# Sixteen gate tiles meet the last 320 tokens inside the prompt's attention A, and VectorE adds the near bias

## What was changed

The first 16 tiles of gate A are multiplied in the projection with the first 768 tokens only, and only these are given the sigmoid and stored. The split last 320 tokens (the last 256 of the prompt and the 64 of the sample) stay in SBUF, and the prompt's attention loads the weights of these 16 tiles again, splits them and multiplies them in 256 steps that stand between its units: 36 before the first logits, 3 or 4 in each unit, 6 at the end. Their sums are stored without a sigmoid, and the merge applies it to the last 320 tokens of all 16 tiles. In the prompt's attention the near bias isn't split and multiplied any more: VectorE takes the logits out of PSUM in pieces and adds the near table (now the whole bias, not its difference from the far value) or the far value. The transposed probabilities have two PSUM banks instead of three and one SBUF slot instead of two, the products with the values one bank instead of two.

```diff
+EARLY = 768
+LATE = T - EARLY
+LATE_GATES = 16
...
-            (QB + 6 * P, 2, "copy", 5), (QB + 8 * P, 2, "copy", None), (GA, 3, "sigmoid", None),
-            (GA + 3 * P, 2, "sigmoid", 6), (GA + 5 * P, 5, "sigmoid", None),
-            (GA + 10 * P, 2, "sigmoid", 7), (GA + 12 * P, 6, "sigmoid", None),
-            ("sample keys", 0), (GA + 18 * P, 1, "sigmoid", None), ("sample keys", 1), (GA + 19 * P, 2, "sigmoid", None),
+            (QB + 6 * P, 2, "copy", 5), (QB + 8 * P, 2, "copy", None), (GA, 1, "early", None),
+            (GA + P, 2, "early", 6), (GA + 3 * P, 4, "early", None),
+            (GA + 7 * P, 2, "early", 7), (GA + 9 * P, 6, "early", None),
+            ("sample keys", 0), (GA + 15 * P, 1, "early", None), ("sample keys", 1), (GA + 16 * P, 1, "sigmoid", None),
             ("sample keys", 2),
-            (GA + 21 * P, 2, "sigmoid", NB), (GA + 23 * P, 8, "sigmoid", None), "bias line", (GA + 31 * P, 1, "sigmoid", None),
+            (GA + 17 * P, 2, "sigmoid", NB), (GA + 19 * P, 8, "sigmoid", None), "bias line", (GA + 27 * P, 5, "sigmoid", None),
             "turn the sample", (ZA, NB, "silu", None), (ZB, NB, "silu", None)]
+    chunks_of = {"copy": TCH, "sigmoid": TCH, "early": TCH[:2], "silu": TCH}
...
-                for c, (t0, w) in enumerate(TCH):
+                for c, (t0, w) in enumerate(chunks_of[kind]):
...
-                act.dma_start(rows(row0), spill[0:m, slot, :]).then_inc(spilled[slot], 16)
+                act.dma_start(rows(row0)[:, 0:t0 + w], spill[0:m, slot, 0:t0 + w]).then_inc(spilled[slot], 16)
...
-                            for c, (t0, w) in enumerate(TCH):
-                                last = pe.matmul(ps[0:m, 3 * slot + c, 0:w], w_[:, q, kq, 0:m], h_[:, k, t0:t0 + w],
+                            for c, (t0, w) in enumerate(chunks_of[kind]):
+                                tokens = h_[0][:, k, t0:t0 + w] if t0 < EARLY else h_[1][:, k, :]
+                                last = pe.matmul(ps[0:m, 3 * slot + c, 0:w], w_[:, q, kq, 0:m], tokens,
...
+class LateGates:
+    def __init__(self, nc, s, ctx, tag, first, points, w_in):
+        self.s, self.first, self.w_in = s, first, w_in
+        self.steps_before = [sum(points[:p]) for p in range(len(points) + 1)]
+        self.tiles = self.steps_before[-1] // KT
+        assert self.steps_before[-1] == self.tiles * KT and max(points) <= 12
+        self.spill = ctx.enter_context(nc.sbuf_tensor(f"gate_{tag}", [P, 2, LATE], F32))
+        self.w_loaded = semaphores(nc, ctx, *[f"late_w_in{q}_{tag}" for q in range(QUARTERS)])
+        self.w_hi_made, self.w_lo_made, self.w_used, self.acc_out = semaphores(
+            nc, ctx, *[f"late_{x}_{tag}" for x in ("w_hi", "w_lo", "w_used", "acc_out")])
+        self.stored = semaphores(nc, ctx, f"late_stored0_{tag}", f"late_stored1_{tag}")
+    def quarters(self, p, ahead):
+        return range(*(min(4 * self.tiles, self.steps_before[x] // 4 + ahead) if x >= 0 else 0 for x in (p - 1, p)))
+    def load(self, sp, p):
+        for n in self.quarters(p, 7):
+            t, q = divmod(n, QUARTERS)
+            if t:
+                sp.wait_ge(self.w_lo_made, n - 3)
+            col = GA + (self.first + t) * P
+            src = self.w_in[0, q * KQ * P:(q + 1) * KQ * P, col:col + P]
+            sp.dma_start(self.s.w_raw[:, q, :, :], src.rearrange("(k p) c -> p k c", p=P)).then_inc(self.w_loaded[q], 16)
+    def split_hi(self, act, p):
+        for n in self.quarters(p, 4):
+            t, q = divmod(n, QUARTERS)
+            if t:
+                act.wait_ge(self.w_used, n - 3)
+            act.wait_ge(self.w_loaded[q], 16 * (t + 1))
+            act.copy(self.s.w_hi[:, q, :, :], self.s.w_raw[:, q, :, :]).then_inc(self.w_hi_made, 1)
+    def split_lo(self, pool, p):
+        for n in self.quarters(p, 4):
+            q = n % QUARTERS
+            pool.wait_ge(self.w_hi_made, n + 1)
+            pool.tensor_tensor(self.s.w_lo[:, q, :, :], self.s.w_raw[:, q, :, :], self.s.w_hi[:, q, :, :].bitcast(F32),
+                               ALU.subtract).then_inc(self.w_lo_made, 1)
+    def multiply(self, pe, p):
+        for step in range(self.steps_before[p], self.steps_before[p + 1]):
+            t, k = divmod(step, KT)
+            q, kq = divmod(k, KQ)
+            if k == 0 and t >= 2:
+                pe.wait_ge(self.acc_out, t - 1)
+            if kq == 0:
+                pe.wait_ge(self.w_lo_made, t * QUARTERS + q + 1)
+            for w_, h_ in ((self.s.w_hi, self.s.h_hi[1]), (self.s.w_hi, self.s.h_lo[1]), (self.s.w_lo, self.s.h_hi[1])):
+                last = pe.matmul(self.s.ps[:, 6 + t % 2, 0:LATE], w_[:, q, kq, :], h_[:, k, :],
+                                 start=k == 0 and w_ is self.s.w_hi and h_ is self.s.h_hi[1],
+                                 stop=k == KT - 1 and w_ is self.s.w_lo)
+            if kq == KQ - 1:
+                last.then_inc(self.w_used, 1)
+    def store(self, act, p):
+        for t in range(self.steps_before[p - 1] // KT if p else 0, self.steps_before[p] // KT):
+            act.wait_ge(self.w_used, QUARTERS * (t + 1))
+            if t >= 2:
+                act.wait_ge(self.stored[t % 2], 16 * (t // 2))
+            act.copy(self.spill[:, t % 2, :], self.s.ps[:, 6 + t % 2, 0:LATE]).then_inc(self.acc_out, 1)
+            act.wait_ge(self.acc_out, t + 1)
+            row = GA + (self.first + t) * P
+            act.dma_start(self.s.pT[row:row + P, EARLY:T], self.spill[:, t % 2, :]).then_inc(self.stored[t % 2], 16)
+    def finish(self, act):
+        for slot in range(2):
+            act.wait_ge(self.stored[slot], 16 * ((self.tiles + 1 - slot) // 2))
...
+def attend_prompt(nc, s, values, rel_bias, w_in, first_gate, gate_tiles):
...
+    AHEAD = RING - 1
+    START = 3
+    points = [12] * START + spread(gate_tiles * KT - 12 * START - 6, len(units)) + [6]
+    def pieces(n, c0, w):
+        n0 = max(0, width[units[n][0]] - NEAR)
+        cut = min(max(n0, c0), c0 + w)
+        return [x for x in ((c0, cut - c0, False), (cut, c0 + w - cut, True)) if x[1]]
...
+            gates.load(sp, 0)
+            load_keys(0)
+            load_q(0)
+            for part, heads in enumerate(table_parts):
+                sp.dma_start(near[:, heads, :], shifted_lines(s, heads.start, P, 1, PER, NEAR)).then_inc(table_in[part], 16)
+            sp.dma_start(far[:, :], rel_bias[N_BUCKETS // 2 - 1, 0:H_A].partition_broadcast(P),
+                         allow_slow_non_contiguous=True).then_inc(far_in, 16)
+            load_keys(1)
+            sp.dma_start(v_raw[:, :, :], values.rearrange("(b p) k d -> p b (k d)", p=P)).then_inc(v_in, 16)
+            load_z(0)
+            load_z(1)
+            for p in range(1, START):
+                gates.load(sp, p)
+            load_q(1)
+            for n in range(len(units)):
+                b, u = units[n]
+                gates.load(sp, START + n)
+                if u == 5 and b + 2 < NB:
+                    load_q(b + 2)
+                if u == 1 and 1 <= b < NB - 1:
+                    load_mask(b + 1)
+                if n % PER == 0 and n >= 2 * PER:
+                    g = n // PER - 2
+                    store_u(g)
+                    load_z(g + 2)
+            for g in range(groups - 2, groups):
+                store_u(g)
+            for k in range(2):
+                sp.wait_ge(u_stored[k], 16 * (groups // 2))
...
+            for p in range(START):
+                gates.split_lo(pool, p)
+            for n in range(len(units)):
+                if n == 0:
+                    scale(0)
+                if n in values_at:
+                    values_lo(values_at.index(n))
+                scale(n + 1)
+                gates.split_lo(pool, START + n)
...
+            gates.split_hi(act, 0)
+            keys_hi(0)
+            q_hi_of(0)
+            gates.split_hi(act, 1)
+            keys_hi(1)
+            gates.split_hi(act, 2)
+            gates.store(act, 2)
+            for n in range(AHEAD):
+                exps(n)
+            act.wait_ge(v_in, 16)
+            act.copy(v_hi[:, :, :], v_raw[:, :, :]).then_inc(v_hi_made, 1)
+            for n in range(len(units)):
+                b, u = units[n]
+                gates.store(act, START + n)
+                gates.split_hi(act, START + n)
+                if u == 3 and b + 1 < NB:
+                    q_hi_of(b + 1)
+                turned_hi(n)
+                if n + AHEAD < len(units):
+                    exps(n + AHEAD)
+            gates.store(act, START + len(units))
+            gates.split_hi(act, START + len(units))
+            gates.store(act, START + len(units) + 1)
+            gates.finish(act)
...
+            def take_logits(n):
+                u, made = units[n][1], 0
+                if n >= RING:
+                    dve.wait_ge(turned, first_bank[n - RING + 1])
+                if n in (0, PER):
+                    dve.wait_ge(table_in[n // PER], 16)
+                for j, (c0, w) in enumerate(chunks(n)):
```

(76 more changed lines are left out.)

226 lines of the change are left out of this document (added).

## What the kernel has to compute

```python
h = rmsnorm(x, norm_g)
qa, ka, va, qi, wi, ki, za, qb, kb, vb, zb, ga, gb = split(einsum('btd,dp->btp', h, w_in))
# attention A: each query attends to the top 256 keys of its indexer's score, 8 heads of 128, 2 key heads
logits = einsum('btkgd,btjkd->btkgj', qa, k_sel) * 128 ** -0.5
bias = bias_a[t5_bucket(key_pos - query_pos)]      # far keys share one bucket
p = softmax(where(valid, logits + bias, NEG))
oa = einsum('btkgj,btjkd->btkgd', p, v_sel)
# merge
ya = einsum('btc,cd->btd', oa * silu(za), w_br_a)
yb = einsum('btc,cd->btd', ob * silu(zb), w_br_b)
y = x + einsum('btd,de->bte', sigmoid(ga) * ya + sigmoid(gb) * yb, w_out)
```

## Baseline

| what | before |
|---|---|
| median of 3 runs | 3,428.65 us |
| time of the profiled execution (its span) | 3,430.3 us |
| TensorE matmul busy | 3,196.8 us (93%), 18,207 instructions |
| VectorE busy | 1,325.4 us (39%) |
| ScalarE busy | 852.5 us (25%) |
| GpSimd busy | 882.6 us (26%) |

### One profiled run, no edit

How to read it: one execution, slowest core, us unless ns; L and a number is a source line. 1 busy time by engine, 2 the same in 40 slices (tenths; PEclk the granted TensorE clock), 3 DMA queues, 4 the chain that set the end, 5 groups by cost and what they waited for, 6 DMA issues and landing times. The chain is left out here.

```text
span 3430.3 us, 48118 instructions
## 1 busy us (share of the span) xinstructions
PE 3196.8 (93%) x18207; PEld 3024.1 (88%) x18221; DVE 1325.4 (39%) x2169; ACT 852.5 (25%) x1761; POOL 882.6 (26%) x652
## 2 busy tenths in 40 slices
PE   5999999999999999999999996975777999989997
PEld 5999999999999999999999995764567999978875
DVE  5000543537264650497000006754994112120411
ACT  4111121222221211311111114543553111031422
POOL 1222212121212122122122113422552222133453
PEclk7999999999999999999999997986998999999999
DMA  4223223222223222122542214233424333262442
GB/s 143 68 74 82 73 63 79 60 78 65 75 60 84 57 78 79 54 65 74 96 111 79 83 59 117 64 93 78 78 54 147 121 104 121 67 227 92 151 155 99
DMA packets 356873, 309.53 MB, mean 90 GB/s; under 512 B 34745, under 2 KB 316441, under 8 KB 353225
## 3 DMA queue, kind: packets, MB, share of 16 engines
q1 hardware_dynamic: 328384, 244.02, 25.4%
q10 hardware_dynamic: 28360, 63.76, 6.6%
HBM read 232.31 MB, written 75.48 MB: 90 GB/s over the span
## 5 line engine op out<-in xcount | busy, mean ns | idle before, releaser
L587 PE MATMUL banks<-h_hi,w_in_tile_hi 128*128 128x384 f32 (+1 forms) x3792 | 838.4, 329 | 10.0 <-POOL w_in_tile_lo L458 7.5
L587 PE MATMUL banks<-h_lo,w_in_tile_hi 128*128 128x384 f32 (+1 forms) x3792 | 837.0, 328 | 0.0
L587 PE MATMUL banks<-h_hi,w_in_tile_lo 128*128 128x384 f32 (+1 forms) x3792 | 836.1, 328 | 0.0
L458 POOL TENSOR_TENSOR w_in_tile_lo<-w_in_tile_raw,w_in_tile_hi 128x512 fp32r<-128x512 f32 x312 | 407.5, 1307 | 1587.5 <-ACT w_in_tile_hi L478 1587.5
L587 PEld LDWEIGHTS banks<-h_hi,w_in_tile_hi 128*128 128x128 f32 (+1 forms) x3792 | 650.6, 187 | 22.8 <-POOL w_in_tile_lo L458 8.1
L587 PEld LDWEIGHTS banks<-h_hi,w_in_tile_lo 128*128 128x128 f32 (+1 forms) x3792 | 648.7, 187 | 0.9
L587 PEld LDWEIGHTS banks<-h_lo,w_in_tile_hi 128*128 128x128 f32 (+1 forms) x3792 | 646.0, 187 | 1.0
L478 ACT CAST w_in_tile_hi<-w_in_tile_raw 128x512 fp32r<-128x512 f32 x312 | 192.9, 620 | 1391.3 <-PE banks L587 1300.0
L754 DVE MAX8 top<-score 128x8 f32<-128x384 f32 (+6 forms) x224 | 247.2, 1103 | 33.0 <-DVE score L757 1.1
L757 DVE MATCH_REPLACE8 score<-top,score 128x384 f32<-128x384 f32 (+6 forms) x224 | 242.9, 1085 | 0.0
L2095 PE MATMUL banks<-w_out_tile_hi,m_hi 128*128 128x512 f32 x576 | 227.1, 394 | 15.7 <-DVE m_lo L2025 13.4
(11 more groups left out here) (243 smaller groups left out, 3531.0 us busy)
## 6 DMA issues: line engine op xcount, KB each, us to landing
w_in_tile_raw<-in_w_in SPq DMA_DIRECT2D x312, 256.0 KB, 2.9
product<-spill ACTq DMA_DIRECT2D x78, 544.0 KB, 3.4
w_out_tile_raw<-in_w_out SPq DMA_DIRECT2D x128, 256.0 KB, 3.1
u_b<-product SPq DMA_DIRECT2D x32, 544.0 KB, 6.3
merged<-u_b ACTq DMA_DIRECT2D x16, 544.0 KB, 7.3
x_rows<-in_x_prompt SPq DMA_DIRECT2D x8, 1024.0 KB, 5.1
b_q_raw<-product SPq DMA_DIRECT2D x16, 512.0 KB, 7.8
w_br_tile_raw<-in_w_br_b SPq DMA_DIRECT2D x64, 128.0 KB, 2.9
```

What stands on the lines that cost most here:

```text
L458: pool.tensor_tensor(s.w_lo[:, q, :, :], s.w_raw[:, q, :, :], s.w_hi[:, q, :, :].bitcast(F32), ALU.subtract).then_inc(lo_made, 1)
L587: last = pe.matmul(ps[0:m, 3 * slot + c, 0:w], w_[:, q, kq, 0:m], h_[:, k, t0:t0 + w], start=(k == 0 and w_ is s.w_hi and h_ is s.h_hi), s ...
```

## Measured

New time over old: 1.0087, so slower.

The changed kernel takes 3,459.65 us (3,456.03 to 3,461.71), the kernel before 3,428.86 us beside it: a ratio of 1.0087, 95% interval 1.0075 to 1.0099. It is 31 us slower. The profiled execution has a span of 3,458.0 us.

A forecast was written before the change was run, and what follows sets the result against it. The prediction took TensorE to bound both stages, the projection and the prompt's attention. Its terms, 18 + 13 + 16 + 7 - 4 = 50 us saved, gave 3,378 us, range 3,345 to 3,408 us.

The forecast's parts named there:

- may stop TensorE for about 4 us: Projection: the first gate tiles get shorter while VectorE's top-k between them doesn't, a loss of about 4 us.
- 112 us of matmuls out of the projection: Projection: 768 matmuls leave it, about 112 us, and the same 112 us go between steps of the prompt's attention.
- 18 us for the near bias: Prompt's attention: 144 near-bias matmuls leave TensorE, between 14 and 25 us, taken as 18 us saved.
- 16 us for gate steps in the gaps of the units: Steady attention: TensorE idles 22 of 170 us; gate steps just ahead of the transposes fill some 16 us.
- 13 us at the start of the attention: Attention's start: near table's split gone, 36 gate steps run before first logits; about 13 us come back.
- 7 us of the clock there: Attention's start: the clock after the idle start was 0.50; a shorter gap saves about 7 us.
- VectorE's pieces, the second splitting of the weights and the sigmoids in the merge: Attention and merge: VectorE's extra pieces and the second weight splitting fit; the sigmoids hide behind the merge's matmuls; no cost.
- The strongest way to the other side: Attention: gate-weight splits delay each of 64 units about a microsecond, and top-k stalls too: 3,440 us; chance of slower 0.07.

The follow-up runs named there:

- the run whose units waited for the split of the probabilities: The changed kernel with no tile moved, so only the near bias on VectorE and the fewer buffers are left: 3,462.12 us, ratio to before 1.0092.

## Looking back

### Why the prediction was wrong

The forecast was 3,378 us, 50 us faster; measured were 3,459.65 us, 31 us slower.

The main cause: TensorE stops twice in the projection, for 25.1 and 33.6 us, because the top-k of query blocks 5 and 6 no longer fits behind the tiles that stand between the score products of one block and those of the next. A round of the top-k takes VectorE 2.28 us on the 768 keys of block 5 and 2.54 us on the 896 of block 6 (distance of two maxima in the trace after), 32 rounds 73 and 81 us; until the next score products start it is 17.3 and 18.5 us more, for the store of the mask, the load and split of the next queries and the load of weights that stands behind them. So 90 and 100 us have to be covered. Before, five whole tiles of 24.0 us (48 x 500 ns) gave 120 us in both places. The change leaves two whole tiles and one of 16.6 us (65 us), and four of 16.6 us (66 us): it shortens the tiles and also moves the scores closer together. 90 - 65 = 25 and 100 - 66 = 34 us are the two stops. With half of the rounds of these two blocks the kernel took 3,399.9 us; with the same tiles in another order, which puts four whole tiles (96 us) into both places, 3,396.7 us, 0.9906 of before.

Point by point:

- That VectorE's top-k between shorter tiles "may stop TensorE for about 4 us": this step failed. The 4 us rested on no row, neither on the length of a top-k round nor on the tiles between two scores. 58.7 us were measured, 55 of the 82 us by which the forecast missed.
- 112 us of matmuls out of the projection: right. With half of those rounds it ended 112.9 us sooner than before, with the tiles in the other order 108.6 us, a stop of 3.2 us remaining.
- 18 us for the near bias (its matmuls taken off TensorE) and 16 us for gate steps in the gaps of the units: right as a sum, 34 us, and partly by luck. In the changed kernel the units took 258 us where they had taken 200; their 220 gate steps are worth 96 us (660 x 146 ns), so 38 us came back. But the near bias moved alone, with all buffers of before, saved nothing (ratio 1.0007, 0.9998 to 1.0017): TensorE's busy time fell by 9 us and the units took 202 us. And the 22 us of idle time from which the gaps were sized lie only to 9 us in the units; the other 13 us are the sample's attention behind them, which waits for its keys. From TensorE's idle and busy time in the units before and after, the 38 us are, as an estimate, 11 us less idle time (19 us before, 8 after) and 28 us less busy time for the same work (181 us before, 250 - 96 after), at a clock of 1.00 instead of 0.93. The units with the near bias moved and fewer buffers, but without gate steps, took 233 us; adding the steps worth 96 us cost 25 us there. What pays is work for TensorE in the waits, and part of these waits the fewer buffers had opened. How much of the 38 us the near bias gave beside the gate steps is not shown.
- 13 us at the start of the attention, where TensorE had waited 18.3 us for the split of the near table, and 7 us of the clock there: wrong, by the sign. The split was only the last to be ready: without it, in the kernel of before with the near bias moved alone, TensorE still waited 14.9 us for the split of the queries, and the first logits came only 3 us sooner. In the changed kernel they came 40.5 us after the projection's last high x high product instead of 19.6 us, with 36 gate steps worth 15.8 us ahead of them: 5 us lost instead of 20 us won. The first weights have to land and be split (12.9 us of waiting), the clock granted over these 40 us is 0.79, and the later steps wait 7.8 us more for their weights. With the keys' loads put ahead of later weights the kernel took 3,459.2 us, with no steps ahead of the logits 3,461.3 us: neither order recovers it.
- VectorE's pieces, the second splitting of the weights and the sigmoids in the merge fit beside TensorE's work: right. TensorE is busy 250 of the units' 258 us, and from the first product of the branches to the end it is 830.3 us after and 830.2 us before.
- The strongest way to the other side, 3,440 us, named stalls of the top-k too, beside splits that delay each of the 64 units by about a microsecond. That delay did not come; the two stops behind the top-k alone were 58.7 us.

The sum with what was measured: the projection's end came 51 us sooner (112 us of matmuls less 58.7 us of stops, and less some 2 us that no run puts down to one place), the attention took 112 - 38 + 5 = 79 us; that makes 28 us slower, the difference of the two profiled executions. The medians differ by 31 us.

### What to carry to other kernels

When work moves off the engine that bounds a stage, look for what ran hidden behind it: a serial chain on another engine (here 90 to 100 us of top-k, store, load and split) needs that many microseconds of other work to hide behind, and the gain ends where that cover does. Work it out stretch by stretch before tiles are shortened, and keep long tiles where the chain runs and short ones where it doesn't. Where the operation that ended a wait had itself been idle through most of it, follow it back in order of time to the operation that ran through the stop; and before a wait is counted as won, look for what would have ended next.

### What the runs showed of the hardware

In the units of the attention, less work on TensorE came with a lower clock and no less time. With 1,551 matmuls in 258 us the clock of the units was 1.00; before, with 1,020 in 200 us, 0.93; with the near matmuls taken out 0.90; in the run whose units waited for the split of the probabilities 0.88, where 888 matmuls kept TensorE as long busy (181.2 us) as 1,020 had before (181.1 us). In both stops of the projection the granted clock went to 0.50, which is 1.2 of 2.4 GHz, after TensorE had been idle, and in the 10 us in which it went on with tiles it was 0.81 and 0.80:

```profile
870.00:880.00 10.00, 0.00 (x0) 0.00 (x0) 2.97 (x4) 0.00 (x0) 0.00 (x0) 0.50 0.27 72
...
890.00:900.00 10.00, 10.00 (x46) 9.68 (x46) 4.01 (x6) 4.51 (x10) 2.55 (x3) 0.81 0.43 119
...
1010.00:1020.00 10.00, 0.00 (x0) 0.00 (x0) 8.95 (x13) 0.00 (x0) 0.00 (x0) 0.50 0.00 0
...
1040.00:1050.00 10.00, 10.00 (x45) 9.45 (x44) 3.97 (x6) 4.01 (x7) 2.93 (x3) 0.80 0.41 122
```

The Trainium skill, page "TensorE: Matmul & The Clock Gate", section "What's actually happening", gives these two levels, the lower one for an idle and the higher one for a busy engine; the trace agrees.

The shortened tiles run at 173 ns for each matmul of 384 columns (two starts 0.35 us apart for a pair). The same page of the Trainium skill, section "Back-to-back issue gap", gives columns over 2.4 GHz plus 2.5 ns for an isolated matmul at the higher clock, by which 384 columns would take an estimated 162.5 ns; the trace shows some 11 ns more in these streams, in which each matmul has a weight load of its own.
